# A decoder trunk's FFN loop: gate partials copied straight into the gate buffer, and the weight loads queued behind the hidden store

### What is the reference?

```python
def conv_ffn(h, st, w_in, wc, w_down):
    z = h @ w_in
    g, st_new = causal_dwconv(z[..., :D_FF], st, wc)      # width 3
    return (jax.nn.silu(g) * z[..., D_FF:]) @ w_down, st_new
# in reference(), for both layers:
#   fp, nfp = conv_ffn(rms_norm(hp, g_ffn[layer]), zf, w_ffn_in[layer], conv_f_w[layer], w_down[layer])
#   hp = hp + fp
```

### What was edited?

Three things are changed. The partials of gate thirds 0 and 1 are copied straight into their place in the gate buffer instead of into `part`, and the waits for the taps and the state copies of the iteration before move from the combine to the copy. In ACT's program the high part of A21 comes ahead of the third copy, and in DVE's program the first combine of a layer comes later. In SyncE's program the two weight loads of an iteration come behind the store of the hidden chunk before.

```diff
--- before.py
+++ after.py
@@ -252,7 +252,6 @@
         assert o2 <= SX0 + 4 * NJ * NB * (KF - 1 + NQ)
         sf_st, o2 = place("sf_st", [P, NJ, NB, KF - 1], F32, SPARE0)
         u2, o2 = place("u2", [P, TS], F32, o2)
-        part, o2 = place("part", [P, TS], F32, o2)
         assert o2 <= SPARE0 + 4 * T
         xo, o2 = place("xo", [P, 9, 2, 4, TS], F32R, X0)
         assert o2 <= W0
@@ -614,15 +613,12 @@
                             copy_piece(*pieces.pop())
 
                 for j in range(NJ):
-                    if j < NJ - 1:
-                        load(base + 2 * j + 3)
-                        load(base + 2 * j + 4)
                     if j > 0:
                         store_hid(j - 1)
                     if j == NJ - 1:
                         load_hid(0)
-                        load(base + 2 * j + 3)
-                        load(base + 2 * j + 4)
+                    load(base + 2 * j + 3)
+                    load(base + 2 * j + 4)
                     if L == 0 and j == 3:
                         sp.wait_ge(ysum_ok, 1)
                         sp.wait_ge(as_ok, CA)
@@ -1291,8 +1287,9 @@
                     act.wait_ge(prod_ok, 3 * jj)
                     dst, src = u2[:, :], ZB
                 else:
-                    act.wait_ge(comb_ok, 4 * jj + 1 if which else max(4 * jj - 1, 0))
-                    dst, src = part[:, :], ZA[j % 2]
+                    act.wait_ge(conv_ok, jj)
+                    act.wait_ge(hist_ok, 3 * jj)
+                    dst, src = third(gbuf[:, PAD:], which // 2), ZA[j % 2]
                 nc.scalar.activation(dst, src, ACT.Copy).then_inc(part_ok, 1)
 
             def first_tiles(L):
@@ -1512,11 +1509,10 @@
                         copy_part(L, j, 1)
                         if more:
                             quad_hi(L, j + 1, Q_A11)
+                            quad_hi(L, j + 1, Q_A21)
                         else:
                             down_hi(0)
                         copy_part(L, j, 2)
-                        if more:
-                            quad_hi(L, j + 1, Q_A21)
                     if more:
                         for q in (Q_S1, Q_A12, Q_S2, Q_S4):
                             quad_hi(L, j + 1, q)
@@ -2064,9 +2060,8 @@
                     dve.wait_ge(step_full, step_at(L, j, (STEP_P2, STEP_G3B, STEP_P3, STEP_P7)[which]))
                     if which == 0:
                         dve.wait_ge(part_ok, 3 * jj + 1)
-                        dve.wait_ge(conv_ok, jj)
-                        dve.wait_ge(hist_ok, 3 * jj)
-                        ins = nc.vector.tensor_tensor(third(gbuf[:, PAD:], 0), ZC, part[:, :], ALU.add)
+                        g = third(gbuf[:, PAD:], 0)
+                        ins = nc.vector.tensor_tensor(g, ZC, g, ALU.add)
                     elif which == 1:
                         dve.wait_ge(hist_ok, 3 * jj)
                         g = third(gbuf[:, PAD:], 2)
@@ -2076,7 +2071,8 @@
                             ins = nc.vector.tensor_tensor(g, ZG, third(rst, 2), ALU.mult)
                     elif which == 2:
                         dve.wait_ge(part_ok, 3 * jj + 3)
-                        ins = nc.vector.tensor_tensor(third(gbuf[:, PAD:], 1), ZB, part[:, :], ALU.add)
+                        g = third(gbuf[:, PAD:], 1)
+                        ins = nc.vector.tensor_tensor(g, ZB, g, ALU.add)
                     else:
                         dve.wait_ge(part_ok, 3 * jj + 2)
                         ins = nc.vector.tensor_tensor(u2[:, :], ZA[j % 2], u2[:, :], ALU.add)
@@ -2184,7 +2180,6 @@
                 for k in range(4):
                     x_lo_part(X_B22, k + 4, 1, 26 + k)
                 quad_low(Q_S4)
-                combine(0, 0)
                 x_sum_lo(X_T3, 30)
                 quad_sum(0, Q_S3)
                 dve.wait_ge(xo_ok, NXO * L + 21)
@@ -2201,7 +2196,7 @@
                     if j > 0:
                         quad_sum(j, Q_S3)
                         hidden(j - 1)
-                        combine(j, 0)
+                    combine(j, 0)
                     combine(j, 1)
                     if more:
                         quad_sum(j + 1, Q_S1)
```

### What does the profiler show before the change?

The page is one execution under the profiler, slowest core; times in us unless marked ns, Lnnn a source line. Parts: engine busy times, 40 slices in busy tenths (PEclk is TensorE's granted clock), DMA queues, the critical chain, the costliest instruction groups (busy, mean ns, idle before and its releaser), DMA issues.

```text
span 2652.8 us, 41667 instructions
## 1 busy us (share of the span) xinstructions
PE 2547.8 (96%) x17036; PEld 2379.0 (90%) x17036; DVE 1651.5 (62%) x2593; ACT 798.5 (30%) x1400; POOL 946.4 (36%) x635
## 2 busy tenths in 40 slices
PE   8999988999999999999999999989799999999997
PEld 8999987999999999987777777769799999999997
DVE  6999777666655655565565555564756556655555
ACT  5111343333333211233333333343433333331112
POOL 1000125666666322241000101123366666652222
PEclk9999998999999999999999999999999999999998
DMA  4111102444443544435344444432187888874321
GB/s 150 42 39 48 43 9 65 139 138 140 136 137 135 192 163 153 160 137 174 121 158 152 131 172 143 167 121 100 32 262 264 268 278 262 273 272 167 97 74 74
DMA packets 106557, 383.93 MB, mean 145 GB/s; under 512 B 23936, under 2 KB 41216, under 8 KB 103936
## 3 DMA queue, kind: packets, MB, share of 16 engines
q1 hardware_dynamic: 106368, 381.26, 43.3%
HBM read 339.15 MB, written 176.04 MB: 194 GB/s over the span
## 4 chain that ended last, share of the span: by engine, by line
PE 64%; DVE 16%; POOL 11%; issue 6%; ACT 2%; DMA 1%; DVEq 0%; SPq 0%; ACTq 0%; POOLq 0%
PE reg L824 19%; PE reg L771 11%; PE reg L1080 9%; PE reg L968 8%; POOL wq L1710 8%; DVE acc L2103 4%; POOL sil L1730 3%; PE reg L897 3%; PE reg L1060 3%; PE ob L1116 3%; DVE wqr L2044 2%; DVE tmp L2131 2%; PE reg L1033 1%; PE reg L1101 1%; PE ob L1101 1%
## 5 line engine op out<-in xcount | busy, mean ns | idle before, releaser
L968 PE MATMUL reg<-xo,wq 128*128 128x352 f32 x5280 | 877.0, 326 | 52.0 <-ACT u L1296 21.8
L968 PEld LDWEIGHTS reg<-xo,wq 128*128 128x128 f32 x5280 | 855.6, 190 | 67.1 <-ACT u L1296 33.7
L824 PE MATMUL reg<-hid,w_sp 128*128 128x352 f32 x3150 | 510.3, 324 | 0.5 <-DVE h L1830 0.5
L824 PEld LDWEIGHTS reg<-hid,w_sp 128*128 128x128 f32 x3150 | 509.9, 189 | 0.8 <-issue 0.8
L485 POOL TENSOR_TENSOR w_sp<-w_raw,w_sp 128x1024 fp32r<-128x1024 f32 x63 | 174.4, 2770 | 745.9 <-ACT w_sp L480 725.5
L1830 DVE TENSOR_TENSOR h<-reg,h 128x1056 f32<-128x1056 f32 x199 | 250.1, 1257 | 275.3 <-PE reg L824 225.6
L1710 POOL TENSOR_TENSOR wq<-wqr,wq 128x512 fp32r<-128x512 f32 x168 | 254.2, 1533 | 183.5 <-DVE wqr L2048 177.5
L771 PE MATMUL reg<-xs,w_sp 128*128 128x352 f32 x1872 | 308.6, 326 | 10.4 <-DVE xs L1819 9.7
L771 PEld LDWEIGHTS reg<-xs,w_sp 128*128 128x128 f32 x1872 | 304.3, 189 | 13.6 <-issue 13.1
L1710 POOL TENSOR_TENSOR wq<-w_raw,wq 128x512 fp32r<-128x512 f32 x168 | 242.1, 1450 | 148.6 <-ACT wq L1283 148.6
L1080 PE MATMUL reg<-xs,w_sp 128*128 128x352 f32 x1512 | 279.5, 332 | 0.4 <-DVE VT L2257 0.4
(11 more groups left out here) (248 smaller groups left out, 2972.8 us busy)
## 6 DMA issues: line engine op xcount, KB each, us to landing
w_raw<-in_wstream SPq DMA_DIRECT2D x192, 512.0 KB, 3.6
out_sv<-in_cache_v SPq DMA_DIRECT2D x16, 4088.0 KB, 16.0
out_sk<-in_cache_k SPq DMA_DIRECT2D x16, 4088.0 KB, 16.2
kvr<-in_kva SPq DMA_DIRECT2D x16, 2048.0 KB, 9.0
kvr<-in_kvb SPq DMA_DIRECT2D x16, 1536.0 KB, 7.0
hid_spill<-tmp SPq DMA_DIRECT2D x44, 528.0 KB, 3.0
hraw<-hid_spill SPq DMA_DIRECT2D x44, 528.0 KB, 4.5
wt<-in_wtab SPq DMA_DIRECT2D x16, 512.0 KB, 5.3
```

The lines of the kernel that those rows point to most:

```text
L824: mm = nc.tensor.matmul(out[:, t, :], w[:, wh, kk * 512 + m * P:kk * 512 + (m + 1) * P], hid[:, par_g, kk, xh, t * TS:(t + 1) * TS], start ...
L968: mm = nc.tensor.matmul(out, w[:, wh, k * P:(k + 1) * P], xo[:, o, xh, k, :], start=(first and k == 0 and wh + xh == 0), stop=(k == 3 and ...
```

### How fast was the old version?

| what | before |
|---|---|
| time, median of 3 | 2653.8 us (2653.79 to 2654.6) |
| the profiled execution: time, span | 2654.6 us, 2652.8 us |
| busy in the span | PE 96%, PEld 90%, DVE 62%, ACT 30%, POOL 36% |
| granted TensorE clock, mean | 0.988 |
| FFN loop of layer 0, 600 to 860 us | PE busy 254.52 of 260.00 us, clock 1.00 |
| one iteration, 627.18 to 648.92 us | PE busy 21.24 us, DVE 13.08, POOL 15.09, ACT 6.64 |
| chain of waits, 560 to 640 us, shares by line | PE L968 20.6%, POOL wq L1710 20.1%, issue 13.3%, DVE acc L2103 13.0%, POOL sil L1730 10.1%, DVE wqr L2044 5.8% |

### What did the forecast say?

A recurrence bounds the steady FFN loop; late loads stretch one step from 4.71 to 8.0 us, so 40 x 3.3 = 132 us, less 1 us at layer starts, is added: 2785 us, between 2740 and 2835 us.

### Faster or slower?

The kernel now needs 6.1% more time.

The kernel after takes 2815.3 us, median of four runs (2814.0 to 2815.9), against 2654.2 us (2653.8 to 2654.6): a ratio of 1.0607, 95% interval 1.0588 to 1.0625, so 161 us or 6.1% slower. The forecast was 2785 us, in a range of 2740 to 2835 us.

A forecast was written before the change was run, and what follows sets the result against it.

The forecast's parts named there:

- The cause: Steady FFN loop: a recurrence sets the period, and weight loads issued behind the hidden store lengthen it, 3.3 us an iteration.
- The DMA's share: First weight load behind the hidden store: landing estimated at 3.5 to 5.5 us, 4.5 in the sum.
- What follows the landing: After the load lands: high part 0.63, copy 0.46, third product's 12 matmuls 1.95, signals about 0.1 us.
- The step from the store's issue to the last combine: Each steady iteration: 0.36 + 4.5 + 0.63 + 0.46 + 1.95 + 0.1 = 8.0 us, where it was 4.71 us.
- the third product: PE, after the copy: 12 matmuls taking 1.95 us, a sixth of 11.71.
- The step taken for the growth of the period: Iterations 1 to 20 of both layers: period grows by 3.3 us (bounds 2.3 to 4.3), 40 x 3.3 = 132 us.
- The swapped high part: ACT's program: the high part of A21 and its weights' landing come ahead of the copy the third product waits for.
- The small edits: Copies into `gbuf` and a layer's first `combine` moved: nearly free, perhaps 0.5 us a layer gained.
- The other side: If unseen slack kept landed weights off the recurrence: about 2650 us; chance given for faster 0.03, same 0.02.

### Why was the prediction right, and which terms it made too small?

**The cause: right.** The forecast said that a recurrence (hidden product, products, sums, taps, silu, next hidden product) sets the period of the FFN loop although TensorE is 98% busy in it, and that weight loads issued behind the hidden store would land on it. The direct proof is two kernels: with the loads ahead of the store again and the rest of the change kept it took 2654.9 us (2652.8 to 2655.9), as before, and with only the first of the two loads put back it took 2655.7 us. The main cause of the 161 us is that one load of 512 KB, with the weight half that the same iteration awaits: issued 8 us ahead of the hidden store it had landed before anyone asked, issued 0.43 us behind the store's issue it made ACT and DVE wait some 4 us in each of 40 iterations. Their idle time until those weights had landed was 171 and 182 us over the kernel after.

**The DMA's share: right in kind, 0.4 us too small in the mean.** A landing of 4.5 us was estimated, between 3.5 and 5.5. From the load's issue to the first read behind it there were 4.9 us in the mean of 38 periods of the loop, 4.4 to 5.8, a few of them above the bound. With the loads just as late but ahead of the store the kernel took 2748.5 us, so 94 us come from the lateness and 67 us from the store ahead.

**What follows the landing: mis-sized.** The step from the store's issue to the last combine was summed to 8.0 us and took 9.57 us in the mean. The landing makes 0.4 us of the difference. The term that was most wrong is the third product: its 12 matmuls and the signals were put at 2.05 us, the matmuls at their time at full clock, and from the first matmul to the last combine it took 3.2 us in the mean. At full clock it took 2.2 us, in 8 iterations of 40. What was left out is what a gap does to the engine behind it: TensorE had been idle for some 2.4 to 4.3 us just before, and then it often worked at the lower of its two levels, 1.2 GHz instead of 2.4. All 132 matmuls of an iteration took 22.8 us in a stretch with a mean granted clock of 0.93 and 21.5 us in one with 1.00; over the kernel PE was busy 55 us longer for the same matmuls. The Trainium skill, page TensorE: Matmul & The Clock Gate, Part 1, says that the clock depends on how busy the array has recently been, between 1.2 and 2.4 GHz. The trace agrees in that each fall from 500 to 900 us stands at a gap of TensorE, but a gap's length alone does not tell which: the clock fell at one of 2.35 us and not at one of 2.92 us.

**The step taken for the growth of the period: wrong.** The forecast let the period grow by as much as this step, 3.3 us. The step grew by 4.7 us (from 4.87 to 9.57) and the period by 4.0 us, as DVE's two sums of weight quarters behind the last combine took 1.8 us and not 2.7 as before, which no term of the forecast had. The two errors have opposite signs; with the step alone put right, 40 x 4.7 = 188 us would have been added, about 2841 us, outside of the stated range. That the forecast came as near as it did is in part luck. The net 0.7 us of 40 iterations are the 30 us between the forecast and the time.

How much of the 55 us was itself on the recurrence, no run separates. The chain of waits from 500 to 900 us holds the third product in each iteration, at 2.2 to 3.75 us, and no other. From the means above, the lower clock made that product about 1 us longer in each iteration, 40 us in all, as an estimate, of which the shorter sums gave a part back.

**The swapped high part: right in kind, small in size.** The forecast put the landing ahead of the copy that the third product waits for. With the copy ahead again and the loads still late the kernel took 2789.9 us, 25 us less. The landing reaches the last combine by two ways, through ACT's copy and the product, and through DVE's sum of the same weights and what stands behind it in DVE's program. The second alone takes 8.0 us from the store's issue in the mean, so closing the first wins little.

**The small edits: right.** With the loads ahead of the store the direct copies, the swap and the later first combine together move the time by a ratio of 0.9994 (0.9984 to 1.0003). The half microsecond a layer that was granted to the combine is too small to be seen.

**The other side.** A slack on the recurrence that would have hidden the landing, and a time near 2650 us, does not exist.

### What carries over to other kernels?

A DMA queue that is issued in program order has a critical path of its own: a prefetch placed behind a store inherits the store's semaphore wait, whatever its slot does. Before moving one, find the first reader of its data and the time from issue to that read. Here the first load had 9.1 us from its issue until DVE's sum first read it, and lost 8.8 of them; moving the second, which is read an iteration later, cost nothing that can be measured. When the wait opens gaps of 2.4 to 4.3 us in TensorE, as here, allow for a slower clock behind them than the steady rows show. And when a step on the recurrence is made longer, look at what stands behind it too: it may get shorter, as the two sums did here.

The read from which the 9.1 us are counted, in the kernel before, where the load was issued at 620.25:

```profile
629.35 0.68 DVE L2040 TENSOR_TENSOR wqr<-w_raw 128x512 f32<-128x512 f32 x1
```

### What was not expected of the hardware?

- The same sum of gaps can go with different clocks. With 49 us of PE waits in 400 us, the granted clock was 0.95 in the kernel after, with 16 waits of up to 4.3 us and 12 falls to half clock, and 0.98 with ACT's order put back, with 28 waits of up to 3.1 us and 5 falls. What else than length decides whether a gap is followed by a fall is not shown: it fell at one of 2.35 us and not at one of 2.92.
- The same DVE scaling of 128x704 took 1.10 us in the mean of the kernel after, 1.25 before, and 1.55 where the queue's order alone was changed, each time with GpSimd at work beside it. What makes the difference was not tried.
